# Inverses of the delta rule on 64x64 blocks in two banks, and the modulation units of block 1 on four column groups of TensorE

## The chip, the cores and the metric

One core of one Trainium2 chip. The metric is device time in microseconds (us), the median of the runs of one kernel; less is better. Everything is computed in fp32. Each fp32 matmul of the program stands in the trace as two weight loads (PEld) and two matmul records (PE).

## The reference, cut to what matters

The program is two transformer-like blocks with a mixture of experts at the end. The change is in block 1's mixer, in the chunked gated delta rule, and in the projection of the conditioning vector that is computed beside it.

```python
def ada_terms(cvec, w_mod, b_mod):          # "modulation": 1024 -> 6 x 1024
    m = jax.nn.silu(cvec) @ w_mod + b_mod
...
def chunk_gated_delta(q, k, v, g, beta, s0):
...
    lower = jnp.einsum("bhnid,bhnjd->bhnij", k_beta, k) * decay_strict
    eye = jnp.eye(C, dtype=jnp.float32)
    t_inv = lax.linalg.triangular_solve(lower + eye, ...)   # one inverse per head and chunk
    u = t_inv @ (v * beta[..., None])
    w = t_inv @ (k_beta * jnp.exp(g_cum)[..., None])
...
    def step(state, xs_n):                  # a scan over the chunks
        v_new = u_n - jnp.einsum("bhcd,bhdv->bhcv", w_n, state)
        new_state = state * d_n[..., None, None] + jnp.einsum("bhcd,bhcv->bhdv", k_n, v_new)
```

The kernel uses chunks of 128 tokens instead of 64: there are 4 token tiles (2 of the context, 2 of the latent), 4 heads and 2 directions, so 32 triangular matrices of 128x128 to invert.

## The kernel before, in words

Five engines run one program each and meet by semaphores. Weights arrive in units of 1 MB in a ring of 8 slots, issued by SyncE (line 2498) when the unit that held the slot has been used. PSUM has eight banks, handed out in rings (class BankRing, line 131): A has four, B three, C one. `take` makes TensorE (PE) wait until the bank's last reader has freed it; `moved` makes an engine wait until a named bank has been read.

The order of the work in the delta rule is written out by hand in the list DELTA (line 520); every engine walks the same list and does its own part of each entry. A group g = 2s + d is one step s of the scan and one direction d; a half is four groups, 16 matrices.

- prepare(half): PE makes the cumulated decays (824), k k^T (830) and, for the latent tiles, k q^T (835); VectorE (DVE, 2069 on) and ScalarE (ACT, 1605) turn them into the lower triangles `dec` and the masks.
- extract(half): PE transposes `dec` (845), and ACT copies it to LTm (1625); PE copies the 32x32 diagonal blocks out of `dec`, straight and transposed (853), 64 matmuls each; DVE masks them and adds the identity (2104, 2107): the seeds Tc and TTc of the inverse and its transpose, 16 matrices x 4 diagonal blocks.
- level(half, lv), lv = 1 to 4: joins blocks of 2^lv within the 32x32 diagonal blocks. PE: L^T T (868), one bank, 64 matmuls of 32x32; DVE masks it into Mc (2112); PE: two products with Mc (880), two banks of 64 matmuls; DVE subtracts them from Tc and TTc (2117).
- join32(half): the same step from blocks of 32 to 64 (893, 904, 913), with DVE writing into T64 and TTm (2125 to 2139); ACT places the diagonal blocks in T64 and TTm (1633, 1635) after `diag_final`; GpSimd clears T64 (2460).
- join64(half): from 64 to 128 with 64x64 matmuls (925, 939), DVE copies (2147) and writes the last corner of TTm (2151); then beta is multiplied in, on DVE for direction 0 (2163) and on ACT for direction 1 (1646).
- advance(s): the scan step (955 to 985), with S updated on DVE (2188); GpSimd prepares the keys of the next step (2470, 2471) once the state matmuls of the last are done, and PE waits for them (kb_ready, 950).
- fill(n), n = 0 to 16: one modulation unit, 1024x256 weights. DVE multiplies the 8 row tiles by the conditioning vector and adds them up (fill, 1889 to 1896), PE sums over the partitions with a column of ones (fill_sum, 581) in the one bank of C, DVE adds the bias (ada, 1908). Units 8 to 23 are done here. The units of block 2 use the same functions later with ring A; they are not changed.

Units 0 to 7 are done at the start by PE alone (ada_rows, 566): a stationary operand of two columns (both conditioning vectors) and 256 moving columns.

```python
        DELTA = [("prepare", 0), ("fill", 0), ("extract", 0)]
        for lv in range(1, 5):
            DELTA += [("level", 0, lv), ("fill", lv)]
        DELTA += [("join32", 0), ("fill", 5), ("join64", 0), ("fill", 6), ("prepare", 1), ("advance", 0), ("fill", 7), ("extract", 1)]
```

## Time and profile before

| | us |
|---|---|
| median of 3 runs (range) | 2354.83 (2343.68 to 2355.89) |
| the profiled execution | 2357.62 |
| its span in the trace | 2355.8 |
| granted TensorE clock over the span | 0.913 of 2.4 GHz |

The span is the time from the first to the last instruction in the trace of the profiled execution; its own time has 1.8 us around it. The delta rule runs from about 288 to 510 us of the span. "Granted clock" is the share of TensorE's full speed that it was allowed: 1.00 is 2.4 GHz and 0.50 is 1.2 GHz. In a timeline, "x" counts the records of a piece, and what stands in square brackets is how long the engine was idle before it and what ended that; "issue" means that nothing the profile shows ended it.

### The profile page before, as it was taken

How to read it: one execution, taken by the hardware profiler on the slowest of the kernel's cores; microseconds unless marked ns; L12 is line 12 of the kernel's file. 1: busy time of each engine (PE TensorE's matmuls, PEld its weight loads, DVE VectorE, ACT ScalarE, POOL GpSimd, SP SyncE). 2: the span in 40 equal slices, each digit the busy share in tenths (PEclk: the TensorE clock that was granted, in tenths of full speed). 3: DMA queues.
4: the chain of work that ended last, by engine and by line, in shares of the span. 5: the costliest groups of instructions: out<-in, count | busy, mean ns of one | idle time of the engine just before them, and what ended most of it. 6: DMA issues, size and time to landing. Idle time of an engine off the chain costs nothing.

```text
span 2355.8 us, 33983 instructions
## 1 busy us (share of the span) xinstructions
PE 2159.6 (92%) x13972; PEld 1798.1 (76%) x13972; DVE 1272.6 (54%) x2162; ACT 905.5 (38%) x1339; POOL 51.1 (2%) x75
## 2 busy tenths in 40 slices
PE   7899766689999899899999988999999999899898
PEld 4646756578888787788888767788788888788787
DVE  0423146444445402333332133888898989788796
ACT  2223403112111212210001222777676867677674
POOL 0000012110000000000000000000000000000000
PEclk8999657579999799899999988899999999999998
DMA  9311012227677533257776102798998989799893
GB/s 297 124 54 54 18 40 74 92 82 259 236 247 250 178 126 107 68 176 257 247 234 195 57 1 99 274 354 310 314 345 303 369 287 379 267 364 318 307 333 114
DMA packets 313739, 483.67 MB, mean 205 GB/s; under 512 B 14461, under 2 KB 202318, under 8 KB 313422
## 3 DMA queue, kind: packets, MB, share of 16 engines
q1 hardware_dynamic: 309920, 478.53, 58.8%
q10 hardware_dynamic: 3630, 2.54, 0.4%
q8 instruction: 129, 2.11, 0.4%
q14 instruction: 60, 0.49, 0.1%
HBM read 479.97 MB, written 1.05 MB: 204 GB/s over the span
## 4 chain that ended last, share of the span: by engine, by line
PE 88%; DVE 5%; issue 4%; ACT 3%; DMA 0%; SPq 0%; DVEq 0%; ACTq 0%
PE bank L622 14%; PE bank L1028 13%; PE bank L1201 11%; PE bank L1203 10%; PE bank L1202 10%; PE bank L1049 6%; PE bank L1094 2%; PE bank L601 2%; PE bank L880 1%; PE bank L670 1%; PE bank L566 1%; PE bank L688 1%; PE bank L1223 1%; PE bank L1210 1%; PE bank L581 1%
## 5 line engine op out<-in xcount | busy, mean ns | idle before, releaser
L2346 DVE TENSOR_TENSOR ring_parts<-ring,ring_parts 128x1024 fp32r<-128x1024 f32 x480 | 583.1, 1224 | 111.0 <-ACT ring_parts L1748 76.0
L1748 ACT ACTIVATE ring_parts<-ring 128x1024 fp32r<-128x1024 f32 x480 | 508.9, 1062 | 201.6 <-PE bank L1203 201.1
L622 PE MATMUL bank<-arena,ring 128*128 128x256 f32 (+1 forms) x1360 | 342.4, 410 | 7.0 <-ACT arena L1441 3.3
L1201 PE MATMUL bank<-ring_parts,xg_parts 128*128 128x512 f32 (+1 forms) x768 | 301.3, 392 | 29.7 <-DVE ring_parts L2346 14.4
L1028 PE MATMUL bank<-arena,ring 128*128 128x256 f32 x1408 | 318.5, 385 | 2.4 <-ACT arena L1441 2.4
L622 PEld LDWEIGHTS bank<-arena,ring 128*128 128x128 f32 x1360 | 260.1, 194 | 78.4 <-issue 42.7
L1028 PEld LDWEIGHTS bank<-arena,ring 128*128 128x128 f32 x1408 | 269.8, 193 | 39.5 <-issue 2.7
L1203 PE MATMUL bank<-ring_parts,xg_parts 128*128 128x512 f32 (+1 forms) x768 | 293.1, 382 | 1.4 <-issue 1.4
L1202 PE MATMUL bank<-ring_parts,xg_parts 128*128 128x512 f32 (+1 forms) x768 | 293.6, 382 | 0.0
L1201 PEld LDWEIGHTS bank<-ring_parts,xg_parts 128*128 128x128 f32 x768 | 149.6, 195 | 57.1 <-issue 28.0
L1202 PEld LDWEIGHTS bank<-ring_parts,xg_parts 128*128 128x128 f32 x768 | 150.0, 195 | 29.1 <-issue 3.2
L1203 PEld LDWEIGHTS bank<-ring_parts,xg_parts 128*128 128x128 f32 x768 | 149.6, 195 | 27.6
L1049 PE MATMUL bank<-arena,ring 128*128 128x256 f32 x704 | 159.1, 384 | 0.0
L1892 DVE SCALAR_TENSOR_TENSOR facc<-ring,cs,facc 128x256 f32<-128x256 f32 x384 | 158.0, 480 | 0.0
L1049 PEld LDWEIGHTS bank<-arena,ring 128*128 128x128 f32 x704 | 133.2, 192 | 17.6
L1201 PE MATMUL bank<-ring_parts,g_parts 128*128 128x512 f32 x352 | 139.1, 395 | 0.0
L1203 PE MATMUL bank<-ring_parts,g_parts 128*128 128x512 f32 x352 | 137.2, 390 | 0.0
L1202 PE MATMUL bank<-ring_parts,g_parts 128*128 128x512 f32 x352 | 137.1, 389 | 0.0
L1931 DVE SCALAR_TENSOR_TENSOR arena<-bank,vec,arena 128x255 f32<-128x255 f32 (+1 forms) x56 | 27.1, 517 | 193.6 <-ACT arena L1676 109.1
L1725 ACT ACTIVATE arena<-bank 128x256 f32<-128x256 f32 x22 | 8.4, 384 | 214.3 <-PE bank L1028 214.3
L1675 ACT ACTIVATE arena<-bank,vec 128x256 f32<-128x256 f32 x22 | 12.4, 563 | 194.5 <-PE bank L1028 194.5
L2281 DVE TENSOR_TENSOR arena<-arena,bank 128x256 f32<-128x256 f32 x22 | 9.3, 421 | 143.8 <-ACT arena L1725 143.8
(331 smaller groups left out, 2403.9 us busy)
## 6 DMA issues: line engine op xcount, KB each, us to landing
ring<-in_moe_w_up_dram SPq DMA_DIRECT2D x176, 512.0 KB, 5.8
ring<-in_moe_w_gate_dram SPq DMA_DIRECT2D x152, 512.0 KB, 5.4
ring<-in_moe_w_down_dram SPq DMA_DIRECT2D x152, 512.0 KB, 5.6
ring<-in_ada_w_dram SPq DMA_DIRECT2D x48, 1024.0 KB, 5.3
ring<-in_w_in_dram SPq DMA_DIRECT2D x39, 1024.0 KB, 5.5
ring<-in_w_mod_dram SPq DMA_DIRECT2D x24, 1024.0 KB, 5.4
ring<-in_w_up_dram SPq DMA_DIRECT2D x22, 1024.0 KB, 5.2
ring<-in_w_out_dram SPq DMA_DIRECT2D x12, 1024.0 KB, 5.1
```

What stands on the lines that cost most here:

```text
L601: ins = mm(bank[:, tt:tt + 1], sq[:, k * T + tt * P:k * T + (tt + 1) * P], ones[:, 0:1], start=k == 0 and tt == 0, stop=k == N["nt"] - 1, ...
L622: ins = mm(bank[:, 0:width], w[:, k, j * P:(j + 1) * P], h[:, k, 0:width], start=k == 0, stop=k == KT - 1)
L1028: ins = mm(bank[:, i * T:(i + 1) * T], w[:, k, j * P:(j + 1) * P], h[:, k, :], start=k == 0, stop=k == KT - 1)
L1049: ins = mm(accs[dt // 2][:, (dt % 2) * T:(dt % 2 + 1) * T], w[:, f % 2, dt * P:(dt + 1) * P], gT[:, f % 4, :], start=f == 0 and dt % 2 == ...
L1094: ins = mm(bank[:, tt * UW:(tt + 1) * UW], h2[:, k, tt * P:(tt + 1) * P], w[:, k, :], start=k == 0, stop=k == KT - 1)
L1201: mm(bank, lh, rh, start=start, stop=False, skip_group_check=True)
L1202: mm(bank, lh, rl, start=False, stop=False, skip_group_check=True)
L1203: return mm(bank, ll, rh, start=False, stop=stop, skip_group_check=True)
L1748: F(wH[n % AHEAD], raw[n % HALVES], ACT.Copy).then_inc(wh_ready, 1)
L1892: ins = V.scalar_tensor_tensor(out=acc, in0=w[:, i, :], scalar=c, in1=acc, op0=ALU.mult, op1=ALU.add)
L1931: ins = V.scalar_tensor_tensor(out=yy[..., 1:T], in0=pp[..., 0:T - 1], scalar=w0[i], in1=yy[..., 1:T], op0=ALU.mult, op1=ALU.add)
L2346: V.tensor_tensor(wL[n % AHEAD], raw[n % HALVES], wH[n % AHEAD], ALU.subtract).then_inc(wl_ready, 1)
```

## The change

- Blocks of 64 (BLK) instead of 32: extract takes the two 64x64 diagonal blocks of each matrix, levels run from 1 to 5, and one join makes 128 out of 64. join32, T64, M64, GpSimd's clears and four semaphores go.
- A half is split into two scan steps s, each with its own banks (8 matrices, 16 matmuls per product). In a level PE does L^T T for both, then the two products for both; DVE's operations are half as wide and twice as many.
- Modulation units 8 to 23 leave DVE: PE multiplies the unit itself, with a stationary operand of 32 equal columns (mod_rows), row tile k in column group k mod 4; ACT copies the 4 x 32 rows out (mod_copy); PE adds the four groups up and turns the row into a column (mod_sum); DVE adds the bias. In the list, fill 5 stands behind level 5, fill 6 behind the join, and in half 1 fills 7 to 11 behind its levels and 12 ahead of the join.

```diff
-BLK = 32
+BLK = 64
...
+        mrow = facc2[:, :, 0, :]
...
-        for lv in range(1, 5):
+        for lv in range(1, 6):
             DELTA += [("level", 0, lv), ("fill", lv)]
-        DELTA += [("join32", 0), ("fill", 5), ("join64", 0), ("fill", 6), ("prepare", 1), ("advance", 0), ("fill", 7), ("extract", 1)]
-        for lv in range(1, 5):
-            DELTA += [("level", 1, lv), ("fill", 7 + lv)]
+        DELTA += [("join", 0), ("fill", 6), ("prepare", 1), ("advance", 0), ("extract", 1)]
+        for lv in range(1, 6):
+            DELTA += [("level", 1, lv), ("fill", 6 + lv)]
             if lv == 2:
                 DELTA += [("advance", 1)]
-        DELTA += [("join32", 1), ("fill", 12), ("join64", 1), ("fill", 13), ("advance", 2), ("fill", 14), ("fill", 15), ("advance", 3), ("fill", 16)]
+        DELTA += [("fill", 12), ("join", 1), ("fill", 13), ("advance", 2), ("fill", 14), ("fill", 15), ("advance", 3), ("fill", 16)]
...
+            def mod_rows(u):
+                w = unit(("mod", 0, u)).rearrange("p (k n) -> p k n", k=KT)
+                bank = rows_of[u] = C.take(pe, ("ada", 0, u))
+                for k in range(KT):
+                    g = 32 * (k % 4)
+                    ins = mm(bank[g:g + 32, 0:UW], cs[:, k, 0:1].to_broadcast([P, 32]), w[:, k, :], start=k < 4, stop=k >= 4)
...
+            def mod_sum(u):
+                mods[0] += 1
+                pe.wait_ge(mrow_ready, mods[0])
+                bank = rows_of[u]
+                for j in range(2):
+                    ins = mm(bank[:, UW + j:UW + j + 1], mrow[:, (mods[0] - 1) % 2, j * P:(j + 1) * P], c_all("pick", 1),
+                             start=True, stop=True)
...
+            def mod_place(n):
+                if n:
+                    mod_sum(7 + n)
+                if n < 16:
+                    mod_rows(8 + n)
...
             def level(half, lv):
...
                 for s in range(2):
...
+                        A.moved(pe, ("dt", half, lv - 1, s))
+                    bank = A.take(pe, ("m1", half, lv, s))
+                    for n in range(8):
+                        for i in range(2):
+                            a = (n % 4) * P + BLK * i
+                            ins = mm(bank[HALF[i], BK(n)], LTm[HALF[i], 2 * s + n // 4, a:a + BLK], Tc[HALF[i], 8 * s + n, :],
+                                     start=True, stop=True)
+                    A.done(("m1", half, lv, s), ins)
                 for s in range(2):
...
+                        A.moved(pe, ("dtt", half, lv - 1, s))
+                    A.moved(pe, ("m1", half, lv, s))
+                    for name in ("dt", "dtt"):
+                        bank = A.take(pe, (name, half, lv, s))
+                        l, r = (TTc, Mc) if name == "dt" else (Mc, TTc)
+                        for n in range(8):
+                            for i in range(2):
+                                ins = mm(bank[HALF[i], BK(n)], l[HALF[i], 8 * s + n, :], r[HALF[i], 8 * s + n, :], start=True, stop=True)
+                        A.done((name, half, lv, s), ins)
...
+            def join(half):                                   # ScalarE
+                act.wait_ge(tt_zeroed, 1)
+                for s in range(2):
+                    A.moved(act, ("dtt", half, 5, s))
+                for i in range(2):
+                    ins = F(TTm[HALF[i], 4 * half:4 * half + 4, :].rearrange("p g (h w) -> p (g h) w", h=4)[:, :, HALF[i]],
+                            TTc[HALF[i], :, :], ACT.Copy)
+                ins.then_inc(diag_placed, 1)
                 for s in range(2):
+                    act.wait_ge(joined, 2 * half + s + 1)
...
+            def join(half):                                   # VectorE
+                for s in range(2):
+                    n = ("m6", half, s)
+                    A.free(n, V.tensor_copy(Mc[:, 8 * s:8 * s + 8, :], blks(A.full(dve, n)[:, :])))
+                dve.wait_ge(diag_placed, half + 1)
...
             def fill_place(n):                                # VectorE
-                if n < 16:
-                    fill(0, 8 + n)
                 if n >= 1:
                     ada(0, 7 + n)
```

## Rows read from the trace of the kernel before

**Rows 1.** The page: busy us per engine; granted clock in 40 slices.
```profile
PE 2159.6 (92%) x13972; PEld 1798.1 (76%) x13972; DVE 1272.6 (54%) x2162; ACT 905.5 (38%) x1339; POOL 51.1 (2%) x75
...
PEclk8999657579999799899999988899999999999998
```

**Rows 2.** Windows: from:to, length, busy us (records) per engine, clock, DMA share, GB/s.
```profile
300.90:305.90 5.00, 2.62 (x258) 2.37 (x257) 4.93 (x11) 0.60 (x1) 5.00 (x8) 1.00 0.03 7
305.90:356.60 50.70, 28.78 (x1553) 26.40 (x1553) 19.33 (x44) 0.00 (x0) 0.36 (x1) 0.50 0.14 45
356.60:378.70 22.10, 14.35 (x265) 13.89 (x264) 18.04 (x51) 6.61 (x16) 0.00 (x0) 0.52 0.45 145
...
394.60:401.80 7.20, 4.63 (x279) 4.26 (x279) 5.96 (x14) 2.06 (x4) 7.20 (x12) 0.99 0.47 148
401.80:459.00 57.20, 36.51 (x1620) 34.31 (x1624) 21.80 (x53) 2.39 (x4) 17.51 (x25) 0.59 0.19 59
459.00:477.20 18.20, 9.17 (x233) 8.36 (x232) 13.87 (x38) 4.98 (x11) 0.00 (x0) 0.50 0.39 130
477.20:509.90 32.70, 27.04 (x188) 26.64 (x188) 16.54 (x47) 6.41 (x14) 10.93 (x16) 0.80 0.18 58
```

**Rows 3.** Timeline of PE, levels 1 to 3: start, length, line, records [idle before].
```profile
310.97 1.93 PE L880 MATMUL bank<-arena 32*32 32x32 f32 x128 [0.34 <-issue]
314.43 1.82 PE L880 MATMUL bank<-arena 32*32 32x32 f32 x118 [1.53 <-issue]
316.18 1.01 PE L581 MATMUL bank<-con,facc 128*128 128x1 f32 x4
317.12 0.31 PE L868 MATMUL bank<-arena 32*32 32x32 f32 x5
...
334.91 0.21 PE L868 MATMUL bank<-arena 32*32 32x32 f32 x1 [3.42 <-issue]
```

**Rows 4.** DMA queues, 300 to 360 and 305 to 327: packets, MB, share.
```profile
q8 instruction: 15, 0.25, 1.7%
...
q8 instruction: 7, 0.11, 2.2%
```

**Rows 5.** Timeline of VectorE, a unit's first and last operation; prepare 1's first.
```profile
316.91 0.61 DVE L1889 TENSOR_SCALAR facc<-ring,cs 128x256 f32<-128x256 f32 x2
...
320.27 0.15 DVE L1908 TENSOR_TENSOR m<-bank,vec 128x2 f32<-128x2 f32 x1
...
378.71 0.68 DVE L2074 SCALAR_TENSOR_TENSOR arena<-bank,con 128x512 f32<-128x512 f32 x1
```

**Rows 6.** Timeline of a join64 burst; its records, ns min/median/max.
```profile
466.56 1.97 PE L925 MATMUL bank<-arena 64*64 64x64 f32 x32
...
L925 PE MATMUL bank<-arena x64: 311/311/363, 363.6 to 468.2; 64*64 64x64 f32 x64
```

**Rows 7.** Windows: the four us after the extract.
```profile
306.00:310.00 4.00, 2.06 (x128) 1.79 (x127) 1.50 (x3) 0.00 (x0) 0.26 (x1) 0.50 0.01 4
```

**Rows 8.** Windows: the first modulation units (line 566).
```profile
32.00:36.00 4.00, 4.00 (x11) 1.18 (x10) 0.00 (x0) 0.00 (x0) 0.00 (x0) 0.50 0.39 115
...
40.00:44.00 4.00, 4.00 (x20) 1.56 (x19) 0.00 (x0) 0.64 (x2) 0.00 (x0) 1.00 0.51 156
```

**Rows 9.** Timeline of PE: one modulation unit of line 566.
```profile
57.64 3.62 PE L566 MATMUL bank<-ring,cs 128*2 128x256 f32 x16
```

**Rows 10.** Instructions by line: count, ns min/median/max, first and last start.
```profile
L2281 DVE TENSOR_TENSOR arena<-arena,bank x22: 420/421/422, 1020.5 to 1236.7; 128x256 f32<-128x256 f32 x22
...
L1725 ACT ACTIVATE arena<-bank x22: 384/384/384, 1020.1 to 1236.2; 128x256 f32<-128x256 f32 x22
...
L1635 ACT ACTIVATE arena<-arena x8: 625/628/630, 358.4 to 462.7; 32x512 f32<-32x512 f32 x8
...
L2163 DVE TENSOR_SCALAR arena<-arena,gates x16: 279/282/288, 373.6 to 477.7; 128x128 f32<-128x128 f32 x16
...
L2470 POOL TENSOR_SCALAR arena<-arena,gates x32: 597/603/866, 295.4 to 496.3; 128x128 f32<-128x128 f32 x32
```

More of the change, by code:

```diff
@@ L906, in join32 @@
[L906 to L921 removed]
+                            n = 4 * d + h
@@ L923, in join64 @@
                         for d in range(2):
[L924 to L926 removed]
+                            n = 4 * d + h
+                            ins = mm(bank[HALF[d], BK(n)], Mc[HALF[1 - d], 8 * s + n, :], TTc[HALF[1 - d], 8 * s + n, :],
                                      start=True, stop=True)
[L928 to L929 removed]
@@ L930, in join64 @@
[L930 to L943 removed]
+                    A.done(("dt6", half, s), ins)
@@ L988, in _ @@
             for what, *args in DELTA:
-                dict(prepare=prepare, extract=extract, level=level, join32=join32, join64=join64, advance=advance,
-                     fill=lambda n: n and fill_sum(C, 0, 7 + n))[what](*args)
+                dict(prepare=prepare, extract=extract, level=level, join=join, advance=advance,
+                     fill=mod_place)[what](*args)
             def head_norm_sum(j):
@@ L1657, in _ @@
             for what, *args in DELTA:
-                if what in ("level", "fill"):
+                if what in ("level",):
                     continue
-                dict(prepare=prepare, extract=extract, join32=join32, join64=join64, advance=advance)[what](*args)
+                dict(prepare=prepare, extract=extract, join=join, advance=advance,
+                     fill=lambda n: n < 16 and mod_copy(8 + n))[what](*args)
             def last_og():
@@ new lines, in level @@
+            def level(half, lv):
+                mask = c_one("pairs", (lv + 1) * BLK)[:, lv * BLK:]
+                for s in range(2):
+                    n = ("m1", half, lv, s)
+                    A.free(n, V.tensor_tensor(Mc[:, 8 * s:8 * s + 8, :], blks(A.full(dve, n)[:, :]), over(mask, 8), ALU.mult))
+                if lv == 1:
+                    dve.wait_ge(seed_ready, 4 * half + 4)
+                for s in range(2):
+                    for name, whole in (("dt", Tc), ("dtt", TTc)):
+                        dst = whole[:, 8 * s:8 * s + 8, :]
+                        n = (name, half, lv, s)
+                        A.free(n, V.tensor_tensor(dst, dst, blks(A.full(dve, n)[:, :]), ALU.subtract))
@@ L2197, in _ @@
             for what, *args in DELTA:
-                dict(prepare=prepare, extract=extract, level=level, join32=join32, join64=join64, advance=advance,
-                     fill=fill_place)[what](*args)
+                dict(prepare=prepare, extract=extract, level=level, join=join, advance=advance, fill=fill_place)[what](*args)
             C.moved(dve, ("ada", 0, 23))
```

248 lines of the change are left out of this document (77 added, 171 removed).

## Prediction

> **What bounds the kernel now.** I read the page first. PE is busy 92% of the span, and the slices of its clock show where the rest lies: in slices 5 to 9 (236 to 530 us) the granted clock is 5 to 7 tenths [rows 1]. From 288 to 510 us that is the delta rule. The windows of that stretch [rows 2] cut it by the program's own steps: both level stretches and both joins together take 148.2 us (50.7, 22.1, 57.2, 18.2), PE is busy for 60% of them (88.8 us), and in three of the four the granted clock is at or near 0.50, the lower of its two levels, 1.2 GHz.
>
> The timeline says why the levels are slow [rows 3]. PE runs 118 to 128 matmul records in 1.8 to 1.9 us and between such bursts sits idle some 1.5 us, put down to "issue", with no engine behind it. 128 matmul records and their 128 weight loads are 256 instructions. The DMA view has the other half: the instruction queue moves 15 packets, 0.25 MB, in 60 us [rows 4], 16 KB each, one per 4.0 us, and seven in 22 us, spaced about 3.65 us, where no weights move. 256 instructions of 64 bytes are 16 KB. So I read a level as bound by the fetch of its instructions: 64 matmuls x 3 products are 192 matmuls, four instructions each (two weight loads, two matmul records), 768, and with the sum of a modulation unit 776: 3.0 fetches, 11.1 us at 3.65. The first level runs from 305.9 [rows 2] to 317.12 [rows 3], 11.2 us; the four of half 0 average 12.7. The difference is late fetches where a weight unit of 1 MB lands (one idle of 3.42 us instead of 1.5 [rows 3]). VectorE's work on a unit, 10 operations from 316.91 to 320.42, 3.5 us, stands beside these fetches in the levels, but not in the joins: there it sits between two steps of the chain, and prepare 1 starts on VectorE only behind one, at 378.71 [rows 5].
>
> **The change part by part.**
> Baseline of the sum: the profiled execution, 2357.6 us (span 2355.8, and 1.8 around it), which is 2.8 over the median of three runs.
>
> *Levels, instructions.* Blocks of 64 give 16 matmuls for each of two banks where there were 64 for one: 32 per product instead of 64, 384 instructions per level instead of 768, but five levels instead of four. With a unit (8 matmuls for its rows, 2 for its sum, 40 instructions) a level is 424 instructions, 1.66 fetches, 6.0 us; one load per unit makes one fetch some 1.9 us late, 7.9.
>
> *Levels, array time.* A 64x64 product of one bank is one burst as in join64 now: 32 records in 1.97 us at clock 0.50 [rows 6]. Less the last record's own 0.31 these are 31 steps of 53.5 ns, so 1.71 us per bank in an unbroken stream, six per level: 10.3 us at 1.2 GHz, 5.1 at 2.4. The 32x32 burst took 1.93 for a whole product [rows 3]: the new form needs nearly twice the array time and half the instructions. The Trainium skill, TensorEngine Tiling (Array Packing), Theoretical Speedup, speaks against it: up to 4 times from tiles of 32, only up to 2 from 64. The sum below doesn't use that; by it the levels would lose what the array loses, which is the rival of the low clock.
>
> *Which clock.* The stretch before the levels is granted 1.00 (300.9 to 305.9), and it falls in 306 to 310, when PE is busy only 2.06 us of 4, with 32x32 bursts [rows 7]. Afterwards the extract and the levels are an unbroken stream, because 128 instructions per product now cost less fetch time (1.8 us) than array time at the low clock (3.4). What a stream of small stationary operands does to the clock is bounded by one stretch: the first modulation units, 128x2 weights with 256 moving columns, have PE busy 4.00 of 4, and the clock goes from 0.50 to 1.00 [rows 8, 9]. A small stationary operand thus doesn't keep it low. No row shows 64x64 in an unbroken stream for longer than 2 us; such a burst stayed at 0.50 [rows 2, 6]. Ends: 1.00 throughout, or 0.50 throughout. I take 1.00, nearest to rows 8, the only stretch of small operands without idle time. The Trainium skill, TensorE: Matmul & The Clock Gate, What's actually happening, says that the default is throttled and activity releases it; the trace agrees (0.50, then 1.00 in rows 8).
>
> *Unit on PE.* 16 records with 256 moving columns ran in 3.62 us at the full clock, one after another [rows 9]: 213 ns a step and a tail of 0.2, 0.83 ns a column, 1.67 at the low clock. On four column groups at once they would take 0.85 and the tail; if groups that share rows wait for each other, 3.6. Nearest rows: at 1.67 ns a column a 64-column record alone would need 107 ns and a 32-column one 53, and they step at 53.5 [rows 6] and 15 [rows 3], two and four at once. So tiles that share neither rows nor columns do overlap, and I take 1.05 for tiles that share rows. No row has column groups alone. The Trainium skill's TensorE page, Packing small matmuls, has a measured 2.38 times for three of them; by that it would be some 1.3. Around it, PE gives the sum (4 records, 1.0 at the low clock [rows 3], 0.5 at the full), then waits for VectorE to read that bank (0.4 with its signals, since one bank holds all units; VectorE's own operation is 0.15 [rows 5]), and changes of tile shape cost drains, 0.2 each by the tails above. A unit costs PE 2.2 us in a level. ScalarE's copy of the row (128x256: 0.38 [rows 10]) runs under the next level; if that cover goes, as with two units in a row (fill 11, fill 12), it is 0.5 us.
>
> A level is then 5.1 + 2.2 + 0.2 (first mask: half-width VectorE operations of 0.42 [rows 10] under 0.86 of the other bank) = 7.5 us of execution. Fetches of a disturbed level need 7.9. They overlap only in part: I take 8.2, between 7.5 and 9.4 (both stalls added). Five: 41.0.
>
> | stretch [rows 2] | before | after | how |
> |---|---|---|---|
> | extract 0 | 5.0 | 3.9 | unit off VectorE; 4 x 0.86 and first seed |
> | levels, half 0 | 50.7 | 41.0 | 5 x 8.2 |
> | join 0, to prepare 1 | 22.1 | 12.8 | below |
> | extract 1 | 7.2 | 5.7 | as above |
> | levels, half 1 | 57.2 | 49.5 | 41.0 + advance 1: 8.5 at the full clock, 11.7 now |
> | join 1 | 18.2 | 12.8 | below |
> | tail | 32.7 | 32.3 | keys on GpSimd bound it |
>
> *Joins.* One join replaces two. Its chain: the last level's unit on PE 2.2, ScalarE's row copy 0.4, its two 64x1024 copies of the diagonal (now 4 x 0.63 [rows 10]; 2.4), then VectorE per pair of groups 2 x 0.4 + 0.2 + 4 x 0.28 [rows 10], twice: 4.2; that is 9.2 us to the end of both. Only then does VectorE read the next unit's sum, and PE, which has that unit's rows queued ahead of prepare 1 (or advance 2), waits for it: + 0.4 + 1.7 + first products 1.5 = 12.8. This is the new wait: in the kernel before, PE had prepare 1 done beforehand. Removed here: a level-like join32, a join64, and two VectorE units of 3.5.
> *Tail.* Units 14 and 15 leave VectorE, but advance 3 also needs GpSimd's keys, 16 x 0.6 us after state 4 [rows 10]: 0.4 us gained. GpSimd's two clears of T64 (0.36 us of its time in half 0's levels) and ScalarE's row copies cost or give nothing on the chain: both engines are mostly idle through the levels (0.4 and 0.0 us busy of 50.7, 17.5 and 2.4 of 57.2 [rows 2]). The constants grow by an eighth in a load that lands long before its use; if that cover went, an eighth of one load's few us.
>
> Sum: 1.1 + 9.7 + 9.3 + 1.5 + 7.7 + 5.4 + 0.4 = 35.1. I give back 3.5 for the clock falling once or twice per half, where a late fetch meets a unit's wait. 2357.6 - 31.6 = 2326.0; less 2.8 to the median: **2323 us**.
>
> **The rivals.**
> *Column groups don't overlap.* + 2.6 us at 13 units on the chain (10 in levels, fills 6, 12, 13): + 34, 2357, no change. For: no row has it. Against: the other groups overlap. 0.13.
> *The clock flickers:* each unit's gap plus a late fetch drops it and half the levels run half low. Low costs 5.1 us per level in products; half of ten levels, + 25, 2348. For: it fell after the 32x32 bursts. 0.10.
> *The low clock (slower side).* PE stays at 1.2 GHz in a stream of 64x64. A level is 10.3 + 1.0 + 0.4 + 1.9 + 0.6 = 14.2 instead of 8.2: + 60; two extracts + 7; minus the 3.5 counted: some + 64, 2387. It decides from a level of about 11.5 us on: ten levels 3.3 us above the forecast eat the gain. For: nearly every row with small tiles stands at 0.50. Against: those rows are all half idle, and rows 8. 0.10.
> *Not what it says:* fetch isn't the limit and "issue" is something per matmul burst. Then array time rules and the gaps go anyway; the result is the forecast or better (levels of 7.5: 2316). 0.07, inside the range.
>
> **How the numbers follow.** Forecast 0.60, with its own range of 2306 to 2340 (levels at 7.5 to 9.4 are -7 to +12, joins +-5, clock 0 to +7). The rivals above take the rest. The range for 8 in 10 reaches from 2304 to 2361: it takes in the forecast, the flicker and the serial groups, and leaves the low clock out. A measurement of this kernel tells some 0.5% (12 us) from no change. Faster by more than that (below 2343): the forecast, the last rival, a third of the flicker, a little of the serial groups: 0.71. Within: 0.15. Slower: 0.14.
>
> **What would show it.** Right: granted clock near 1.00 from 300 to the end of each half's levels; about 8.2 us from one first product to the next; instruction packets still 3.6 us apart in the levels, but fewer than two per level; four unit records starting within some 20 ns of one another and 16 in about 1.1 us; VectorE below a third busy in the levels; at the joins PE waiting 3 us or more for a VectorE read of the unit's bank. Wrong: clock 0.50 with PE above 9 tenths busy in the levels (low clock); unit records 213 ns apart (serial groups); idle put down to "issue" over 2 us per level (fetch worse than taken); or a gain outside 296 to 510 us.

## The result and the profile after

The changed kernel takes 2291.7 us (median of 4 runs, 2287.7 to 2297.6) beside 2349.3 for the kernel before in the same runs; the ratio is 0.974 (95% interval 0.971 to 0.977). In a later comparison on another chip it was 2300.1 beside 2355.9, 0.976 (0.973 to 0.979). The forecast was 2323 with a range from 2304: right in sign, but the gain is 56 to 58 us by the medians (61 by the first ratio) and not 32, and 2291.7 lies outside the range. The profiled execution took 2291.15 us (span 2289.3).

The page after: busy times, granted clock, the instruction queue.
```profile
PE 2152.9 (94%) x12500; PEld 1788.5 (78%) x12500; DVE 1240.9 (54%) x2052; ACT 907.4 (40%) x1343; POOL 47.1 (2%) x73
...
PEclk8999799989999799899999987999999999999998
...
q8 instruction: 115, 1.88, 0.3%
```
The fifth to ninth slices of the clock, 6 5 7 5 7 before [rows 1], are now 7 9 9 9 8. PE has 1472 records fewer, and its busy time fell by only 6.7 us: what went is idle time.

The windows after, cut at the same steps as [rows 2] (from:to, length, busy us (records) per engine, clock, DMA share, GB/s).
```profile
296.90:300.70 3.80, 3.80 (x129) 3.76 (x130) 2.50 (x4) 0.74 (x2) 3.80 (x7) 1.00 0.00 0
300.70:344.10 43.40, 38.36 (x1068) 34.45 (x1062) 23.66 (x40) 1.53 (x4) 0.68 (x1) 1.00 0.32 102
344.10:354.40 10.30, 6.80 (x98) 5.48 (x95) 4.87 (x17) 5.31 (x12) 0.00 (x0) 0.83 0.58 195
354.40:372.00 17.60, 15.77 (x138) 15.15 (x137) 13.06 (x30) 14.04 (x41) 2.52 (x5) 1.00 0.00 1
372.00:375.70 3.70, 3.70 (x129) 3.70 (x130) 2.48 (x4) 0.81 (x2) 3.70 (x7) 1.00 0.02 4
375.70:426.60 50.90, 45.90 (x1132) 41.73 (x1127) 25.79 (x48) 3.92 (x8) 18.18 (x26) 1.00 0.27 87
426.60:437.00 10.40, 6.00 (x108) 4.21 (x104) 5.03 (x18) 5.31 (x12) 0.00 (x0) 0.96 0.59 194
437.00:465.80 28.80, 26.43 (x224) 24.41 (x220) 5.28 (x15) 5.93 (x12) 9.29 (x16) 0.90 0.22 74
```
In both level stretches the clock is 1.00 from end to end and PE is busy for 88 and 90% of them. VectorE is busy for 55 and 51%, where the prediction had less than a third. Against the prediction's table:

| stretch | before | predicted | after |
|---|---|---|---|
| extract 0 | 5.0 | 3.9 | 3.8 |
| levels, half 0 | 50.7 | 41.0 | 43.4 |
| join 0 | 22.1 | 12.8 | 10.3 |
| prepare 1 to extract 1 | 23.1 | 21.6 | 21.3 |
| levels, half 1 | 57.2 | 49.5 | 50.9 |
| join 1 | 18.2 | 12.8 | 10.4 |
| tail | 32.7 | 32.3 | 28.8 |
| sum | 209.0 | 173.9 | 168.9 |

The row of join 1 begins with a whole modulation unit (fill 12, 426.6 to 429.2) and ends at advance 2's first product; counted from its own first product that join takes 7.9 us.

So the delta rule gained 40.1 us, where 35.1 stood in the sum and 31.6 after the 3.5 for the clock. Of the 66.5 us between the two profiled executions, 4.0 lie ahead of extract 0 and **22.4 behind the head norm**, in code that both kernels share.

A level in the timeline of PE after (start, length, line, records, idle before); behind the dots, two lines of a later level.
```profile
308.14 0.61 PE L604 MATMUL bank<-con,facc 128*128 128x1 f32 x4
309.16 1.07 PE L592 MATMUL bank<-ring,cs 128*32 128x256 f32 x16 [0.41 <-DVE m L1912]
310.16 2.08 PE L902 MATMUL bank<-arena 64*64 64x64 f32 x64
312.15 3.10 PE L916 MATMUL bank<-arena 64*64 64x64 f32 x98
315.46 1.14 PE L916 MATMUL bank<-arena 64*64 64x64 f32 x30 [0.21 <-issue]
...
328.42 1.75 PE L916 MATMUL bank<-arena 64*64 64x64 f32 x53
331.64 2.43 PE L916 MATMUL bank<-arena 64*64 64x64 f32 x75 [1.47 <-issue]
```
A level is 6.4 us of products (310.16 to 316.53, where the next sum starts) and 2.0 of unit: sum, 0.41 of waiting for VectorE, rows. The 16 records of the rows ran in 1.07 us, against 3.62 one after another [rows 9]. Idle time put down to "issue", 1.5 us behind every 128 records before [rows 3], comes five times in the ten levels ahead of L916 and makes 3.9 us together, the longest 1.47.

The first join, timelines of VectorE and PE.
```profile
344.87 1.29 DVE L2130 COPY arena<-bank 128x512 f32<-128x512 f32 x2 [1.88 <-PE bank L928]
346.69 0.86 DVE L2136 TENSOR_SCALAR arena<-bank 64x256 f32<-64x256 f32 x2 [0.53 <-ACT arena L1629]
...
350.29 0.16 DVE L1912 TENSOR_TENSOR m<-bank,vec 128x2 f32<-128x2 f32 x1
354.41 0.69 DVE L2078 SCALAR_TENSOR_TENSOR arena<-bank,con 128x512 f32<-128x512 f32 x1 [3.96 <-PE bank L854]
```
```profile
346.87 0.61 PE L604 MATMUL bank<-con,facc 128*128 128x1 f32 x4
350.60 1.79 PE L592 MATMUL bank<-ring,cs 128*32 128x256 f32 x16 [3.12 <-DVE m L1912]
352.31 2.06 PE L854 MATMUL bank<-con,gates 128*128 128x128 f32 x8
```
This is the predicted new wait: the read of the sum (350.29) stands behind the whole join on VectorE, PE idles 3.12 us, and the clock falls (0.83 in that window), so that the rows take 1.79 instead of 1.07.

### The profile page after: what moved, and what is told of

Read it like the earlier page. It is cut to its first block, busy times and chain, and to the rows that moved or that the text cites. A ratio compares the mean times of both kernels' runs of the same rounds, so it can differ in the third digit from the quotient of the medians.

```text
span 2289.3 us, 30957 instructions
## 1 busy us (share of the span) xinstructions
PE 2152.9 (94%) x12500; PEld 1788.5 (78%) x12500; DVE 1240.9 (54%) x2052; ACT 907.4 (40%) x1343; POOL 47.1 (2%) x73
## 3 DMA queue, kind: packets, MB, share of 16 engines
HBM read 480.10 MB, written 1.05 MB: 210 GB/s over the span
## 4 chain that ended last, share of the span: by engine, by line
PE 90%; DVE 5%; ACT 3%; issue 1%; DMA 0%; SPq 0%; DVEq 0%; ACTq 0%
PE bank L652 15%; PE bank L1025 14%; PE bank L1198 11%; PE bank L1200 11%; PE bank L1199 11%; PE bank L1046 6%; PE bank L1091 2%; PE bank L631 2%; PE bank L916 2%; PE bank L700 1%; PE bank L562 1%; PE bank L718 1%; PE bank L1220 1%; PE bank L1207 1%; PE bank L1266 1%
## 5 line engine op out<-in xcount | busy, mean ns | idle before, releaser
L2325 DVE TENSOR_TENSOR ring_parts<-ring,ring_parts 128x1024 fp32r<-128x1024 f32 x480 | 583.1, 1224 | 92.7 <-ACT ring_parts L1751 56.5
L1751 ACT ACTIVATE ring_parts<-ring 128x1024 fp32r<-128x1024 f32 x480 | 508.9, 1062 | 182.7 <-PE bank L1200 182.2
L1198 PE MATMUL bank<-ring_parts,xg_parts 128*128 128x512 f32 (+1 forms) x768 | 296.7, 386 | 23.2 <-DVE ring_parts L2325 16.4
L1200 PE MATMUL bank<-ring_parts,xg_parts 128*128 128x512 f32 (+1 forms) x768 | 289.9, 378 | 0.0
L1199 PE MATMUL bank<-ring_parts,xg_parts 128*128 128x512 f32 (+1 forms) x768 | 289.6, 377 | 0.0
L1198 PEld LDWEIGHTS bank<-ring_parts,xg_parts 128*128 128x128 f32 x768 | 147.3, 192 | 51.1 <-issue 23.4
L1200 PEld LDWEIGHTS bank<-ring_parts,xg_parts 128*128 128x128 f32 x768 | 146.9, 191 | 26.5
L1199 PEld LDWEIGHTS bank<-ring_parts,xg_parts 128*128 128x128 f32 x768 | 147.4, 192 | 25.2
L1895 DVE SCALAR_TENSOR_TENSOR facc<-ring,cs,facc 128x256 f32<-128x256 f32 x288 | 118.0, 479 | 0.0
```

The source lines that it names most:

```text
L1198: mm(bank, lh, rh, start=start, stop=False, skip_group_check=True)
L1199: mm(bank, lh, rl, start=False, stop=False, skip_group_check=True)
L1200: return mm(bank, ll, rh, start=False, stop=stop, skip_group_check=True)
L1751: F(wH[n % AHEAD], raw[n % HALVES], ACT.Copy).then_inc(wh_ready, 1)
L1895: ins = V.scalar_tensor_tensor(out=acc, in0=w[:, i, :], scalar=c, in1=acc, op0=ALU.mult, op1=ALU.add)
L2325: V.tensor_tensor(wL[n % AHEAD], raw[n % HALVES], wH[n % AHEAD], ALU.subtract).then_inc(wl_ready, 1)
```

## The experiments

The table comes from windows cut at the same instructions in every trace: "delta rule" is from extract 0 to the head norm, "behind" from there to the end, "run" the profiled execution. Each ratio is against runs of the kernel before on the same chip, whose medians were 2349.3 to 2357.2. A single execution differs from the next, so verdicts go by the ratios: the stretch ahead of extract 0 has the same code in all 18 profiles and takes from 296.9 to 306.1 us.

| kernel | delta rule | behind | run | median | ratio to before (95%) |
|---|---|---|---|---|---|
| before | 209.0 | 1845.9 | 2357.6 | 2354.1 | 1 |
| before, again | 210.4 | 1838.6 | 2354.8 | - | - |
| units only | 237.3 | 1833.6 | 2372.4 | 2370.0 | 1.007 (1.004-1.010) |
| columns doubled | 213.1 | 1836.8 | 2350.9 | 2349.6 | 0.998 (0.996-0.999) |
| before + 16 products | 214.1 | 1833.0 | 2347.6 | 2341.9 | 0.996 (0.994-0.999) |
| before + 32 | 205.6 | 1825.9 | 2331.2 | 2331.1 | 0.990 (0.987-0.993) |
| before + 64 | 221.3 | 1837.5 | 2359.3 | 2356.5 | 1.003 (1.001-1.006) |
| after | 168.9 | 1823.5 | 2291.2 | 2291.7 | 0.974 (0.971-0.977) |
| after, again | 170.7 | 1822.4 | 2298.2 | 2300.1 | 0.976 (0.973-0.979) |
| blocks only | 182.7 | 1822.3 | 2306.2 | 2306.0 | 0.980 (0.977-0.983) |
| one column group | 202.8 | 1823.7 | 2334.5 | 2330.8 | 0.989 (0.987-0.992) |
| banks in turn | 189.9 | 1832.1 | 2323.1 | 2319.4 | 0.988 (0.984-0.992) |
| after + 32 | 177.6 | 1832.6 | 2310.5 | 2306.1 | 0.978 (0.975-0.982) |
| after + 64 | 181.4 | 1826.3 | 2310.1 | 2307.2 | 0.979 (0.976-0.982) |
| rows later | 165.9 | 1823.6 | 2290.9 | 2292.9 | 0.973 (0.970-0.977) |
| sum apart | 155.6 | 1830.7 | 2292.5 | 2286.3 | 0.973 (0.969-0.977) |
| sum apart, again | 155.8 | 1836.8 | 2295.8 | 2288.3 | 0.970 (0.967-0.973) |
| sum apart + 16 | 159.0 | 1825.1 | 2286.8 | 2286.8 | 0.972 (0.969-0.974) |

**Units only.** The kernel before with mod_rows, mod_copy and mod_sum, without the blocks of 64.

> The kernel before with the modulation units alone moved to TensorE; blocks of 32, four levels and two joins stay. Fetch theory: a level issues 776 + 32 instructions and stays bound by their fetch, 12.7 us and the unit's rows in the gaps, so both level stretches together change by less than 5 us either way; the joins lose their VectorE units: prepare 1 starts some 6 us earlier and join 1 is some 5 us shorter; total 8 to 18 us under the kernel before, level clock still 0.50. Rival (VectorE's units hold up the levels): both level stretches shorten by 3.5 us for each of nine units, 30 us, and this part alone gives more than half of the 58.

Both missed: 16 us slower. The level stretches take 59.7 and 71.0 us instead of 50.7 and 57.2. A level's timeline on PE:
```profile
314.19 1.93 PE L916 MATMUL bank<-arena 32*32 32x32 f32 x128 [1.59 <-issue]
317.64 0.33 PE L916 MATMUL bank<-arena 32*32 32x32 f32 x7 [1.53 <-issue]
317.89 1.01 PE L610 MATMUL bank<-con,facc 128*128 128x1 f32 x4
319.32 1.94 PE L598 MATMUL bank<-ring,cs 128*32 128x256 f32 x16 [0.41 <-DVE m L1956]
```
The stops for instructions stay, the clock stays low, and between 317.89 and 321.19 the unit stands in PE's stream, 3.3 us at 1.2 GHz, where a sum of 1.0 stood. VectorE's 3.5 us had been hidden in the levels. Work moved to the engine that sets the end was paid for there; the units paid off only together with the blocks.

**Blocks only.** The changed kernel with units 8 to 23 on VectorE as before.

> The changed kernel with its modulation units left on VectorE as before: the 64x64 blocks and two banks alone. Fetch and clock theory: products keep the full clock, a level is 5.1 us of array and 6.0 of fetch, but VectorE now has 6 x 0.69 + 3.5 + 0.15 = 7.8 us per level and stands in the chain: levels of 8.5 to 9.5 us, joins of some 16; total 20 to 35 us under the kernel before. Rival (the clock is kept up by the dense 128-row unit products, not by the 64x64 ones): without the units the clock falls to 0.50 in the levels, they take 12 us or more, and the total is within 10 us of the kernel before.

A ratio of 0.980: the blocks alone bring three quarters of the gain. That is 48 us, more than the 20 to 35 expected. In the delta rule it is 26.3; the rest lies mostly behind it (1822.3), which the expectation had left out. The level stretches take 49.7 and, with advance 1, 56.5 us, so a level is 9.9 and not 8.5 to 9.5. What the units add can be seen in VectorE's and PE's timelines of a level:
```profile
314.60 2.46 DVE L1895 SCALAR_TENSOR_TENSOR facc<-ring,cs,facc 128x256 f32<-128x256 f32 x6
317.09 0.42 DVE L1899 TENSOR_TENSOR facc<-facc 128x256 f32<-128x256 f32 x1
317.43 0.15 DVE L1911 TENSOR_TENSOR m<-bank,vec 128x2 f32<-128x2 f32 x1
317.50 1.28 DVE L2117 TENSOR_TENSOR arena<-bank,con 128x512 f32<-128x512 f32 x2
...
318.28 3.91 PE L916 MATMUL bank<-arena 64*64 64x64 f32 x127 [2.31 <-issue]
```
The mask (L2117) waits behind the unit, and PE for the mask: 2.31 us idle, put down to "issue" although VectorE had ended the mask just before. With faster levels, VectorE's unit is no longer hidden.

**One column group.**

```diff
-                    g = 32 * (k % 4)
-                    ins = mm(bank[g:g + 32, 0:UW], cs[:, k, 0:1].to_broadcast([P, 32]), w[:, k, :], start=k < 4, stop=k >= 4)
+                    ins = mm(bank[:, 0:UW], cs[:, k, 0:1].to_broadcast([P, P]), w[:, k, :], start=k == 0, stop=k == KT - 1)
```


> The changed kernel with each unit's eight products on one column group of 128 equal columns, one after another, and no adding up of groups. Theory (groups overlap fully): a unit's 16 records take 3.6 us instead of 1.07, + 2.5 us at 13 units on the chain: 30 to 34 us above the changed kernel, and still some 24 below the kernel before. Rival (other waits cover it): less than 15 us above.

The delta rule got 33.9 us longer; the median lies 39 above that of the changed kernel on another chip, 35 by the ratios (30 to 34 were expected). PE's timeline, the rows of one unit:
```profile
318.29 3.69 PE L591 MATMUL bank<-ring,cs 128*128 128x256 f32 x16 [0.41 <-DVE m L1911]
```
3.69 us against 1.07 on four groups, 3.4 times. The Trainium skill's page TensorE: Matmul & The Clock Gate, Packing small matmuls, has 2.38 times for three column groups of 512 moving columns; three groups weren't run here.

**Columns doubled.** The kernel before; each product of a level takes 64 moving columns instead of 32, and the next product overwrites the additional ones.

> The kernel before with 64 moving columns in place of 32 in the level products of 32x32 (each product also writes the next block's place, which the next product then overwrites): array time doubled, the number of instructions the same. Fetch theory: 3.4 us of array per product at the low clock fit under 3.65 us of fetch, so a level stays at 12 to 13 us; and as the stream is now nearly unbroken the clock may rise to 1.00 and stay; total within 6 us of the kernel before. Rival (array time or the low clock binds the levels): every product takes 1.7 us more, 24 products: 41 us slower.

A window over the levels of half 0, and the timeline of PE in it:
```profile
303.50:354.20 50.70, 32.08 (x1552) 30.07 (x1552) 19.21 (x44) 0.00 (x0) 1.76 (x3) 0.87 0.15 45
```
```profile
309.39 2.15 PE L881 MATMUL bank<-arena 32*32 32x64 f32 x138 [0.84 <-issue]
313.05 1.82 PE L881 MATMUL bank<-arena 32*32 32x64 f32 x118 [1.51 <-issue]
```
The stretch is the same 50.7 us, although the columns are twice as many and the clock went from 0.50 to 0.87. So neither the array nor the clock set the levels before: the instructions did. The trace of the kernel before shows where. With PE's weight loads, matmuls and semaphore instructions numbered in the order of their starts, it has 20 stops of more than 1.2 us put down to "issue" from 300 to 465 us, and 18 of them lie at a number that leaves 193 or 194 when divided by 256: where PE stops, it is at the same place of a piece of 256 instructions. That is hard to explain by anything that belongs to the bursts themselves.

**Banks in turn.** The changed kernel with each level's bank 0 done to the end before bank 1; the same instructions in another order.

> The changed kernel with the two banks of a level one after the other instead of interleaved: first product, mask, second and third product of bank 0, then the same of bank 1. The same instructions. If the interleaving hides VectorE's mask (0.69 us and the signals around it, 0.2 before and 0.3 after), each level gets 2 x 1.2 us longer, the ten 24 us, and the kernel 2314 to 2318 us. Rival: PE waits for instructions at those places anyway, so the mask costs under 1 us a level: 2292 to 2302.

2319.4, a little above the 2314 to 2318 expected: 28 us over the changed kernel, 21 of them in the delta rule. PE's timeline shows the wait in its full length:
```profile
315.96 1.15 PE L902 MATMUL bank<-arena 64*64 64x64 f32 x32
317.94 2.08 PE L915 MATMUL bank<-arena 64*64 64x64 f32 x64 [0.84 <-DVE arena L2117]
```
The interleaving hides two such waits per level, 20 of 0.84 us, 17 of the 21. The other 7 us of the median lie behind the delta rule (1832.1). They stay unexplained, and where the stream is cut isn't the reason: PE has as many instructions ahead of the head norm as in the changed kernel, 8589 with the semaphore instructions.

**Rows later.** The changed kernel with the next unit's rows behind prepare 1 and behind advance 2.

```diff
-        DELTA += [("join", 0), ("fill", 6), ("prepare", 1), ("advance", 0), ("extract", 1)]
+        DELTA += [("join", 0), ("sum", 6), ("prepare", 1), ("rows", 6), ("advance", 0), ("extract", 1)]
```


> The changed kernel with the rows of the unit behind each join issued after prepare 1 and after advance 2 instead of ahead of them; the sum and VectorE's read stay where they are. If the wait of 3.12 us at each join for VectorE's read is what the chain pays there, with 1.5 to 1.8 us of rows behind it: prepare 1's first VectorE operation comes at some 6.3 us after the join's first product instead of 10.3, advance 2 starts 4 to 6 us after its join's first product instead of 7.9, and the kernel ends 5 to 8 us earlier than the changed one (2284 to 2287 beside 2292). Rival: prepare 1 is bound by its own chain and by the wait for GpSimd's keys, so that the start moves and the end of advance 0 and of advance 3 doesn't: within 1.5 us of the changed kernel.

Counted from their own first products the joins became 6.2 and 4.4 us instead of 10.3 and 7.9, as expected, but the kernel 2292.9: no gain. Of the 7.6 us the delta rule kept 3.0. The levels of half 1 gave back 1.5 and the tail 2.8. In the tail one unit more stands between the advances, so that advance 3 starts 19.7 us after advance 2 instead of 18.0, and at a lower clock. PE's timeline:
```profile
433.93 3.55 PE L952 MATMUL bank<-arena 128*128 128x128 f32 x16 [1.03 <-DVE arena L2145]
...
453.60 3.78 PE L952 MATMUL bank<-arena 128*128 128x128 f32 x16
```

**Sum apart.** The sum of a unit goes to a bank of ring B, so that VectorE's read of it holds nothing up.

```diff
-                bank = rows_of[u]
+                bank = B.take(pe, ("msum", 0, u))
...
-                    ins = V.tensor_tensor(m1[:, c, 0], bank[:, UW:UW + 2], v(0, V_BMOD + 2 * u, 2), ALU.add)
+                    ins = V.tensor_tensor(m1[:, c, 0], bank[:, 0:2], v(0, V_BMOD + 2 * u, 2), ALU.add)
```


> The changed kernel with the sum of a unit in a bank of its own (of the ring of three), so that PE has no wait for VectorE's read ahead of the next unit's rows; the rows' bank comes free with ScalarE's copy. The waits that go: 15 of them, 12.2 us, of which two of 3.1 at the joins. If they lie on the chain: the levels' stretches 3 to 4 us shorter together, each join 3 us, the kernel 7 to 11 us faster than the changed one (2281 to 2285 beside 2292). Rival: the time only moves on, to the next engine's wait, as with the rows issued later (there both joins got 4 us shorter and the whole stayed at 2293): 2289 to 2294.

> The kernel with the sum in a bank of its own again, in more rounds and beside the changed kernel on the same chip. Its stretch from the clearing of the inverses to the head norm was 13 us shorter than the changed kernel's, its median only 5 us lower. If the gain is real and partly lost to a worse place of the cuts (waits are instructions too): again 3 to 9 us faster than the changed kernel, with the stretch from the head norm to the end at 1827 to 1834. If that stretch was luck: 10 to 14 us faster. If the gain moves on altogether: equal within 2 us.

The join on PE, and a window over the whole delta rule:
```profile
351.42 0.61 PE L603 MATMUL bank<-con,facc 128*128 128x1 f32 x4
351.95 1.07 PE L591 MATMUL bank<-ring,cs 128*32 128x256 f32 x16
352.95 1.16 PE L853 MATMUL bank<-con,gates 128*128 128x128 f32 x8
```
```profile
294.80:459.50 164.70, 150.36 (x3074) 136.32 (x3072) 89.56 (x194) 43.90 (x111) 47.20 (x69) 1.00 0.29 92
```
The waits are gone, the clock is 1.00 throughout, and the delta rule is 13 us shorter in both profiles, more than the 12.2 us of waits. On the same chip as the changed kernel it was 12 us faster in the median (2288.3 beside 2300.1; 3 to 9 were expected, or 10 to 14 without a loss to the cuts), while in separate comparisons the ratios were 0.973 and 0.974. In the first run its median was 5 us below that of the changed kernel on another chip, where 7 to 11 were expected. So it is faster, by an amount that isn't settled (some 2 us by the ratios of separate comparisons, 12 on one chip); part is lost behind the delta rule (1830.7 and 1836.8 there instead of 1823).

**Small products added in extract 0.** After the last block of the transposed extract, N times again:

```diff
+                        for _ in range(N):
+                            ins = mm(bank[BK(3), 15 * BLK:15 * BLK + 8], block, eye[:, 0:8], start=True, stop=True)
```
Each is four instructions, so 64 are one piece of 16 KB (256 instructions of 64 bytes), 32 half, 16 a quarter.

> The kernel before with 32 more small products in extract 0, half a piece. Theory of the pieces: its stretch from the head norm to the end falls from 1834 to 1846 to 1822 to 1828 us, so that it is faster than the kernel before by 5 to 18 us although it does more (2336 to 2349 beside 2354). Rival: the stretch stays at 1833 to 1846 and the whole is 1 to 3 us slower.

> The kernel before with 64 more small products in extract 0, one whole piece of instructions. With 32 (half a piece) it was 24 us faster than the kernel before, and the stretch from the head norm to the end took 1825.9 instead of 1845.9 us. Theory of the pieces: with a whole piece the cuts are back where they were, the stretch is again 1833 to 1846 us, and the kernel is 6 to 14 us slower than before (8 us of products and one more fetch): 2360 to 2370. Rival, any additional instructions there help: the stretch stays near 1826 and the whole is 2330 to 2342.

> The kernel before with 16 more small products in extract 0, a quarter of a piece. Theory of the pieces: the stretch from the head norm to the end lies between those of none (1845.9) and of half a piece (1825.9), 1826 to 1842; the whole 2336 to 2352. Rival: there is no order in it, and it lies outside.

> The changed kernel with 32 more small products (8 moving columns, written over a block with its own values) in extract 0: 128 more instructions on PE, half a piece of 16 KB, and some 1 to 2 us of array time. Identical code from the head norm to the end took 1845.9, 1836.8 and 1833.6 us in the three kernels with 13972 or 14228 matmul records (which differ by two whole pieces) and 1823.5, 1822.3 and 1823.7 in the three with 12500 or 12244 (again whole pieces apart); the two families are 11.5 pieces apart. Theory of the pieces: where the instruction stream is cut sets whether a late fetch falls on a spot where PE has nothing queued, so this kernel's stretch from the head norm to the end goes from 1823.5 to 1833 to 1846, and the whole to 2303 to 2316. Rival, chance or something that belongs to the delta rule's blocks (the constants, what state PE's clock is left in): it stays at 1821 to 1826, and the whole at 2292 to 2295.

> The changed kernel with 64 such products: 256 more instructions, one whole piece. Theory of the pieces: the cuts behind it stand where they stood, so the stretch from the head norm to the end is again 1822 to 1825 us and the whole 2294 to 2298, by the 2 to 5 us that the products and one more fetch take. Rival: if it moves with e6, the cause is something that depends on time and not on where the pieces are cut; the stretch then lies anywhere between 1820 and 1846.

> The same with 16 more small products in extract 0, a quarter of a piece, some 2.3 us of work. If the cuts of the kernel with the sum apart stand badly, moving them by a quarter changes the stretch from the head norm to the end by 3 to 8 us in one direction or the other; the whole then lies 1 to 6 us below or 5 to 10 us above that kernel. If cuts matter no more there, it is 2 to 3 us slower.

With **more** work the kernel before became 26 us faster than its own runs on that chip (2331.1 beside 2357.2, ratio 0.987 to 0.993; 2336 to 2349 were expected); with twice as much it lost it all again. Its stretch behind went 1838.6 (the second profile; the first has 1845.9), 1833.0, 1825.9, 1837.5 for none, a quarter, half and a whole piece. In the delta rule the levels moved too: 45.0 and 54.8 us with half a piece, 50.4 and 57.6 in the second profile without. In the changed kernel half a piece made the stretch behind 9 us longer (1832.6), a whole one left 3 of that (1826.3). The expectations had the order right and missed sizes: 1833 or more for the changed kernel with 32, at most 1825 with 64. The products themselves cost more in the changed kernel than expected, 4.6 us for 32 and 9.4 for 64 in extract 0, so it took 2307.2 with 64 and not 2294 to 2298; the kernel before with 64 took 2356.5, below the 2360 to 2370 given. A quarter in the kernel with the sum apart brought 1825.1 instead of 1830.7 and 1836.8, at nearly the same median.

Two windows behind the head norm, the kernel before again and with 32:
```profile
514.40:2352.90 1838.50, 1752.08 (x8302) 1487.96 (x8302) 1080.94 (x1708) 774.88 (x1047) 0.00 (x0) 0.95 0.69 238
503.40:2329.20 1825.80, 1747.19 (x8302) 1483.61 (x8302) 1081.52 (x1708) 774.87 (x1047) 0.00 (x0) 0.96 0.69 239
```
The same 8302 records keep PE busy for 1752 and 1747 us: the clock is part of it. The rest is idle time, and some of it can be seen at the experts. In the kernel before, the timelines of PE and VectorE at the sixth expert, and the branches of that line in PE's own stream (ns min/median/max, first and last start):
```profile
2013.83 0.77 PE L1201 MATMUL bank<-ring_parts,xg_parts 128*128 128x512 f32 x1 [3.11 <-DVE ring_parts L2346]
2014.39 0.63 PE L1202 MATMUL bank<-ring_parts,xg_parts 128*128 128x512 f32 x1
2014.82 0.63 PE L1203 MATMUL bank<-ring_parts,xg_parts 128*128 128x512 f32 x1
2018.37 0.59 PE L1201 MATMUL bank<-ring_parts,xg_parts 128*128 128x512 f32 x1 [2.92 <-issue]
```
```profile
2010.55 2.58 DVE L2346 TENSOR_TENSOR ring_parts<-ring,ring_parts 128x1024 fp32r<-128x1024 f32 x2 [1.21 <-ACT ring_parts L1748]
```
```profile
L1343 PEldq COMPARE_BRANCH  x8: 4200/5442/6920, 1482.4 to 2221.1; - x8
```
There are two kinds of stop. The first one, 3.11 us, stands at every expert. Each begins with a branch on its number of tokens (`with pe.If(count > NARROW)`, 1343), and in this one the record of the branch ends at 2013.67, 0.16 before the first product, while VectorE had split its weight by 2013.13. In all 18 profiles the first product comes 0.16 to 0.92 us behind the end of the branch, so the branch ends this stop, whether the trace names VectorE or "issue". Five profiles are cut like the kernel before, as they differ by whole pieces (its own two, units only, columns doubled, before + 64), and seven like the changed one (its own two, blocks only, one column group, banks in turn, after + 64, rows later). The eight branches take 41.8 to 44.8 us together in the five and 40.8 to 45.2 in the seven: they vary, but not with the cuts.

The second kind, 2.92 us here, comes a few records later with nothing behind it, and it moves with the cuts. In all of the five it comes at the sixth and at the eighth expert, 4.3 to 6.2 us together. Before + 16 has one, at the fourth expert (3.1 us); before + 32 and all of the seven have none over 1.2 us; after + 32 has one of 2.0. The sixth expert in the second profile and in before + 64:
```profile
2019.66 0.59 PE L1201 MATMUL bank<-ring_parts,xg_parts 128*128 128x512 f32 x1 [4.04 <-issue]
```
```profile
2023.62 0.59 PE L1204 MATMUL bank<-ring_parts,xg_parts 128*128 128x512 f32 x1 [1.83 <-issue]
```
Around the stops PE runs at the low clock (0.63 us a record; 0.39 at the full clock).

**Both once more.**

> The changed kernel once more, for a second profile. If where the instruction stream is cut explains the 22 us outside the delta rule, the stretch from the head norm to the end repeats within 3 us (1820.5 to 1826.5). If most of it was the luck of one execution, it lands anywhere from 1823 to 1840. Time 2288 to 2296 either way.

> The kernel before once more, for a second profile. By the cuts alone, the stretch from the head norm to the end repeats at 1843 to 1849 us; since three kernels with their cuts in the same places had 1833.6 to 1837.5, I rather expect 1833 to 1842, which would make some 8 us of the 22 the luck of the execution shown and the rest the cuts.

The changed kernel's stretch behind repeated at 1822.4, as expected from the cuts; its median of 2300.1 lay above the 2288 to 2296 given. The kernel before had 1838.6: not the 1843 to 1849 that the cuts alone would have asked for, but in the range rather expected, so that some of the 22.4 us was the luck of the execution shown.

## Why the prediction missed

- *What bounds the levels* was right: idle time behind each 128 records was instruction fetch. Doubling the columns left the levels at 50.7 us, the stops lie at the same place of each 256 instructions, and halving the instructions took most of the idle time away.
- *The clock* was right: 1.00 in ten levels. It fell at the two joins, where the prediction had a late fetch meeting a unit's wait in the levels; the 3.5 us given back weren't lost.
- *The unit on PE* was right: 1.07 us for the rows (1.05 taken), 2.0 in all (2.2 taken), 3.4 times by column groups. *Its new wait* at the joins too: 3.12 us each.
- *A level* is 8.7 us on average in half 0 (43.4 / 5), not 8.2. The product term was too small: 192 records in 6.0 us of work, 31 ns a step, and not 26.7; halving the 53.5 ns of the low clock took all of it for array time. "Half-width operations of 0.42" was plainly wrong: a bank has 8 matrices with blocks of 64, so the operations are still 128x512 and take 0.69, twice as many; the "half as wide" in the description of the change is wrong in the same way. VectorE is busy for half of the levels instead of a third. It cost nothing, as PE's next bursts cover them.
- *The joins* came out 2.5 and 2.4 us shorter. At join 0 the last unit ahead of it (2.2, and 0.4 for the copy of its row) stood in the sum twice: as the fifth level's unit, and at the head of the join's chain. At join 1 the row does hold such a unit, fill 12, but it ends at advance 2's first product, and the 1.5 us for first products didn't belong there.
- *The tail* was put at 0.4 us of gain, and is 3.9. From advance 2 to advance 3 it is 18 us as before, but not because GpSimd's keys bound both, as the prediction had it. In the kernel before, the keys held only the second direction, for 0.6 us at 498.02. In the changed kernel PE came to advance 3 from the rows of unit 23 and ran it without idle time; the last key operation ended at 455.92, when PE was still in the first direction:
```profile
453.17 1.93 PE L592 MATMUL bank<-ring,cs 128*32 128x256 f32 x16 [0.41 <-DVE m L1912]
455.04 2.79 PE L952 MATMUL bank<-arena 128*128 128x128 f32 x16
```
```profile
455.32 0.60 POOL L2445 TENSOR_SCALAR arena<-arena,gates 128x128 f32<-128x128 f32 x1
```
  The units on PE took the place of the 4.6 us in which PE had waited for VectorE's unit. The gain is in advance 3, which ran at a clock of 0.92 instead of 0.70 (10.8 instead of 14.6 us). The step looked for the wait's length and not for the clock behind it.
- *Everything outside* the delta rule had no term in the sum, that is, it was put at nothing without a reason: this is the step that failed. Behind the head norm 22.4 us went, and a gain outside 296 to 510 us is what the prediction itself had named as a sign of being wrong. With the measured 40.1 us of the delta rule alone the forecast would have been some 2315, inside the range.
- *What stood in its place.* The stretch behind took 1833.6 to 1845.9 us (mean 1838.5) in the five profiles cut like the kernel before, and 1822.3 to 1832.1 (mean 1824.8) in the seven cut like the changed one. So 13.7 of the 22.4 us lie between the two groups, and the rest is the luck of the executions shown. The shifts say that most of the 13.7 follows from where the instruction stream is cut: half a piece more took the kernel before from 1838.6 down to 1825.9 (a whole one: 1837.5), and the changed one up by 9. The changed kernel has 2944 matmul and weight load instructions fewer and 20 semaphore instructions more on PE, together 11.4 pieces fewer, that is some half a piece left over. Of the 13.7 us, 8.7 are busy time of the same records at a lower clock, and 5 idle time; the second stops at the experts (4.3 to 6.2 us, then none) are the part whose place was found. What lowers the clock elsewhere stays open, and so do differences that aren't cuts: banks in turn has the same count of instructions as the changed kernel and 9 us more, and the sum apart, a 16th of a piece further, has 7 to 13 more.
- The 4.0 us ahead of extract 0 are chance: that point lies at 300.9 and 304.0 in the kernel before, at 296.9 and 303.2 in the changed one. So is part of the 26 us of before + 32 as far as the profiles go: of 23.6 us between them 6.2 lie ahead of the added products.

The rivals: one column group for each unit cost 35 to 39 us (34 were given for groups that don't overlap), the low clock and the flicker didn't come. The page of the Trainium skill TensorEngine Tiling (Array Packing), Theoretical Speedup, allows 4 times for tiles of 32 and 2 for 64, which speaks for blocks of 32. The traces show that the array's share did not decide here: bursts of 118 to 138 records of 32x32 took 1.8 to 2.2 us, with 32 columns or 64, and behind each PE stood idle for instructions.

## What to carry to other kernels

Where PE's small products come in bursts of 128 records with idle time of "issue" between, count instructions first; larger blocks can pay although they use the array less fully. A change that removes or adds instructions moves every later cut of the stream, and in the kernel before that alone was worth 9 us (a quarter of a piece) to 26 us (half) by the medians: measure a change of a few tens of us at two or more offsets (half a piece of dummy products) before crediting it. And when work moves to the bounding engine, give its result a bank of its own, here the waits on a shared one, 0.4 us in every level and 3.1 at each join, made 12 us.

## What the runs showed of the hardware that wasn't expected

- Where PE stopped for instructions in the delta rule of the kernel before, it did so at the same place of each 256 instructions, 18 times of 20.
- A branch in PE's own stream takes 4.2 to 6.9 us, eight times in every profile, and PE's next product waits for its end.
- 16 to 64 additional small products made the kernel before 9 us faster (a quarter of a piece), 26 faster (half) and 6 slower (whole), by medians on the same chip: the time of identical code depends on where the pieces of 16 KB are cut.
- 32x32 records step at 15 ns whether they have 32 or 64 columns, and whether the clock is granted at 0.50 or 0.87 on average; 64x64 records step at 53.5 ns at the low clock and at 31 at the full one, less than a factor of two.
- Four column groups that share all rows of the array overlap almost fully: 1.07 us against 3.69.
